# A hybrid attention encoder on one core: ACT's exponentials and DVE's map mixing stand in the half unit of their scores instead of one half unit later

## The chip, the core and the metric

The kernel runs on one core of a Trainium2 chip. Its engines are TensorE (PE), VectorE (DVE), ScalarE (ACT), GpSimd (POOL) and SyncE (SP), each with an instruction stream of its own, executed in order; they wait for each other by semaphores only. The metric is the time of one execution on the device in microseconds (us). Three runs of the kernel before the change took 1263.39, 1266.84 and 1264.66 us: median 1264.66.

## The reference

Two layers of an encoder on 256 tokens of width 1024, all in float32. Each layer is a token mixer and a channel mixer, both with a residual and a LayerNorm:

```python
for l in range(DEPTH):                       # DEPTH = 2
    mix = hybrid_mixer(x, w_in[l], w_out[l], beta_mix[l], ...)
    x = layer_norm(ALPHA * x + mix, ln1_g[l], ln1_b[l])
    f = swiglu(x, ...) if l % 2 == 0 else moe_swiglu(x, ...)   # top 2 of 8 experts
    x = layer_norm(ALPHA * x + f, ln2_g[l], ln2_b[l])
```

The mixer projects x to 3072 columns of q, k, v and splits them over three groups of heads:

```python
# A: 4 heads, differential: two score maps of depth 32 a head
p = softmax(q_i k_i^T * 32 ** -0.5); pd = p[0] - lam * p[1]; o = rms_norm(pd v)
# B: 6 heads, three dilated windows merged by their softmax denominators
# C: 6 heads, neighbourhoods on a 4 x 64 grid with a learned bias
y = (concat(A, B, C) * beta_mix) @ w_out
```

Groups A and B rotate part of q and k (rotary embedding).

## The kernel before

Every product with a weight is made in two parts: a float32 weight is split into `w_hi` (ACT rounds `raw`, `split_hi`, L642 to L644) and `w_lo` (DVE subtracts, `split_lo`, L913 to L915), and TensorE adds x_hi w_hi + x_lo w_hi + x_hi w_lo. Weights come in units of 1 MB (128 partitions x 2048), by SP's queue into a ring of 6 raw slots; a unit is split into a ring of 3 slots (`NH`), so the split of unit u+3 waits until TensorE has used unit u (`unit_used`).

In the mixer the 12 units u of `w_in` are the frame. A half unit (u, tt) is the product of one unit with one of the two tiles of 128 tokens (`column_half`, 12 matmuls). Two units of the same columns accumulate in PSUM bank 6 + tt, and ACT copies them out (`proj_copy`). The attention is threaded through the halves. It has 20 pairs a: 0 to 3 and 4 to 7 are the heads of group A (kind a) for query tiles 0 and 1, 8 to 13 are kind b, 14 to 19 kind c, two heads a pair. Tables give the half in which TensorE issues each step, behind the column piece and in this order: scores(a) (`SCORES_AT`), the transposes of the probabilities (`SLOT_AT`, as a rule pair a-2), the product with the values (`VALUES_AT`, pair a-3). Between them stand, for each pair:

- DVE `row_max` (L979 to L999): the negated row maximum; for kinds b and c first the scaled scores plus bias, to SBUF.
- ACT `exps` (L677 to L689): two exponentials with row sums.
- DVE `mix_maps` (L1001 to L1011), kind a only: normalise the two maps and combine them.
- ACT `prob_copy` (L691 to L700): the transposed probabilities from PSUM bank 4 to SBUF. The transposes of pair a wait for the copy of pair a-1 (`p_in`).

Before the change, `EXPS_AT` puts exps(a) and mix_maps(a) one half unit behind scores(a). `qk_group` transposes q and k (TensorE) and splits them (`qk_hi` on ACT, `qk_lo` on DVE). When the last value product of a segment is done, `squares`, `merge_a` (group A) or `merge` (B, C) on DVE read bank 5 (`o_read`, for which the next segment's first value product waits) and write the merged heads; `merged_group` transposes and splits these. After the units of `w_in` come the remaining pairs, threaded through the four units of `w_out` (`out_half`), and the first LayerNorm (`norm_sums`, `normalise`), which begins when the first output bank is done (`bank_done`). POOL raises the variance to the power -1/2 for each token tile (`inverse_roots`) and in layer 0 takes over one `w_lo` split between the two.

All orders on ACT and DVE are written out by hand in the loops at L741 to L784 and L1127 to L1188.

## Time and profile before

| | |
|---|---|
| median of three runs | 1264.66 us |
| the profiled execution | 1263.39 us, span 1261.4 us |
| TensorE busy | 1203.4 us (95%) |
| DVE, ACT, POOL busy | 904.0 (72%), 706.6 (56%), 46.0 us (4%) |
| moved by DMA | 300.13 MB, mean 238 GB/s |
| chain that ended last | PE 88%, DVE 4%, issue 2%, DMA 2%, POOL 2%, ACT 1% |

The span is the profiled execution from its first to its last instruction; all times of rows are microseconds from its start. The chain is followed back from the last instruction: at each step to what released it, or to the instruction before it on its engine. The first mixer's units run from about 10 to 113 us, its end and the norm to 156; layer 1's mixer begins at about 340.

### The profile page before, as it was taken

The numbers are of one execution on the slowest core, as the hardware profiler recorded it, in microseconds if no ns is written. First come the engines' busy times: TensorE is split into PE (matmuls) and PEld (weight loads), VectorE is DVE, ScalarE is ACT, GpSimd is POOL, SyncE is SP. The second block draws the span as 40 slices with busy tenths as digits, with TensorE's granted clock in tenths as the row PEclk, the third lists the DMA queues.
The fourth block names the chain that finished last, engine by engine and source line by source line (L and its number), as shares of the span: only waits on it lengthen the run. The fifth ranks groups of instructions, "written<-read, shape, count | busy, mean of one in ns | idle before, by whom it ended". The sixth has DMA issues, their size and how long they took to land.

```text
span 1261.4 us, 14966 instructions
## 1 busy us (share of the span) xinstructions
PE 1203.4 (95%) x5856; PEld 988.8 (78%) x5856; DVE 904.0 (72%) x844; ACT 706.6 (56%) x723; POOL 46.0 (4%) x45
## 2 busy tenths in 40 slices
PE   7999899999999994999999999999999999999993
PEld 6778788888777784888888888888888888878883
DVE  4886745454668665588898778878867788887673
ACT  4565344343355540676766565766666577766550
POOL 3000200000220000000000000000000000000000
PEclk9999999999999995899999999999999999999997
DMA  9933365555483001989988798988988799887850
GB/s 298 349 101 101 124 211 190 179 189 176 161 241 123 1 1 35 363 306 312 318 305 306 289 325 274 337 312 303 345 294 289 263 344 316 311 314 276 306 195 37
DMA packets 126788, 300.13 MB, mean 238 GB/s; under 512 B 4938, under 2 KB 7128, under 8 KB 126704
## 3 DMA queue, kind: packets, MB, share of 16 engines
q1 hardware_dynamic: 124304, 291.52, 66.3%
q0 software_dynamic: 2112, 6.87, 2.2%
q8 instruction: 51, 0.84, 0.3%
q10 hardware_dynamic: 288, 0.63, 0.1%
q14 instruction: 33, 0.27, 0.1%
HBM read 297.88 MB, written 1.12 MB: 237 GB/s over the span
## 4 chain that ended last, share of the span: by engine, by line
PE 88%; DVE 4%; issue 2%; DMA 2%; POOL 2%; ACT 1%; DVEq 0%; POOLq 0%; ACTq 0%
PE bank L1440 20%; PE bank L1441 20%; PE bank L1857 12%; PE bank L1498 11%; PE bank L1870 6%; PE bank L1526 5%; PE bank L1605 2%; PE bank L1714 2%; PE bank L1821 1%; PE bank L1699 1%; DMA raw<-in_w_in 1%; DVE w_lo L915 1%; PE bank L1837 1%; POOL rstd L605 1%; PE bank L1445 1%
## 5 line engine op out<-in xcount | busy, mean ns | idle before, releaser
L915 DVE TENSOR_TENSOR w_lo<-raw,w_hi 128x2048 fp32r<-128x2048 f32 x273 | 620.3, 2288 | 253.6 <-ACT w_hi L644 252.4
L644 ACT ACTIVATE w_hi<-raw 128x2048 fp32r<-128x2048 f32 x275 | 522.1, 1917 | 275.6 <-PE bank L1498 136.4
L1440 PE MATMUL bank<-w_hi,xT_hi 128*128 128x512 f32 (+1 forms) x832 | 326.5, 394 | 10.2 <-DVE xT_lo L927 3.5
L1441 PE MATMUL bank<-w_hi,xT_lo 128*128 128x512 f32 (+1 forms) x832 | 321.2, 388 | 0.0
L1440 PEld LDWEIGHTS bank<-w_hi,xT_hi 128*128 128x128 f32 x832 | 157.4, 189 | 42.5 <-issue 7.1
L1441 PEld LDWEIGHTS bank<-w_hi,xT_lo 128*128 128x128 f32 x832 | 157.4, 189 | 30.1
L1498 PE MATMUL bank<-w_lo,xT_hi 128*128 128x512 f32 (+1 forms) x640 | 168.0, 385 | 0.0
L1498 PEld LDWEIGHTS bank<-w_lo,xT_hi 128*128 128x128 f32 x640 | 117.6, 188 | 25.6 <-DVE w_lo L915 2.3
L1440 PE MATMUL bank<-w_hi,hT_hi 128*128 128x512 f32 x312 | 122.0, 391 | 2.0 <-issue 2.0
L1441 PE MATMUL bank<-w_hi,hT_lo 128*128 128x512 f32 x312 | 121.5, 389 | 0.0
L1857 PE MATMUL bank<-w_hi,xs 128*128 128x512 f32 x336 | 93.0, 398 | 0.0
L1857 PE MATMUL bank<-w_lo,xs 128*128 128x512 f32 x336 | 90.1, 390 | 0.0
L1526 PE MATMUL bank<-w_lo,hT_hi 128*128 128x512 f32 x312 | 83.4, 389 | 0.0
L1857 PEld LDWEIGHTS bank<-w_lo,xs 128*128 128x128 f32 x336 | 63.1, 188 | 13.6
L1857 PEld LDWEIGHTS bank<-w_hi,xs 128*128 128x128 f32 x336 | 61.0, 188 | 12.1
L1440 PEld LDWEIGHTS bank<-w_hi,hT_hi 128*128 128x128 f32 x312 | 58.6, 188 | 14.7 <-issue 2.6
L1526 PEld LDWEIGHTS bank<-w_lo,hT_hi 128*128 128x128 f32 x312 | 58.6, 188 | 12.2
L1441 PEld LDWEIGHTS bank<-w_hi,hT_lo 128*128 128x128 f32 x312 | 58.6, 188 | 12.0
L1605 PE MATMUL bank<-w_lo,xT_hi 128*128 128x512 f32 x192 | 51.6, 390 | 0.0
L605 POOL TENSOR_TENSOR rstd<-var_eps,tab 128x1 f32<-128x1 f32 x8 | 12.2, 1524 | 1073.3 <-DVE var_eps L1073 1073.3
L1870 PE MATMUL bank<-w_hi,hs 128*128 128x512 f32 x168 | 46.5, 398 | 0.0
L1870 PE MATMUL bank<-w_lo,hs 128*128 128x512 f32 x168 | 45.0, 390 | 0.0
(202 smaller groups left out, 1097.6 us busy)
## 6 DMA issues: line engine op xcount, KB each, us to landing
raw<-in_moe_w_gate SPq DMA_DIRECT2D x70, 1024.0 KB, 5.4
raw<-in_moe_w_up SPq DMA_DIRECT2D x70, 1024.0 KB, 5.6
raw<-in_moe_w_down SPq DMA_DIRECT2D x70, 1024.0 KB, 5.3
raw<-in_w_in SPq DMA_DIRECT2D x24, 1024.0 KB, 8.6
raw<-in_ffn_w_gate SPq DMA_DIRECT2D x11, 1024.0 KB, 5.1
raw<-in_ffn_w_up SPq DMA_DIRECT2D x11, 1024.0 KB, 5.1
raw<-in_ffn_w_down SPq DMA_DIRECT2D x11, 1024.0 KB, 4.9
raw<-in_w_out SPq DMA_DIRECT2D x8, 1024.0 KB, 5.6
```

What stands on the lines that cost most here:

```text
L605: nc.gpsimd.tensor_tensor(rstd[:, tt:tt + 1], var_eps[:, tt:tt + 1], const("minus_half")[:, 0:1], ALU.pow).then_inc(rstd_ready, 1)
L644: nc.scalar.activation(w_hi[:, n % NH, :], raw[:, n % NR, :], ACT.Copy).then_inc(hi_done, 1)
L915: nc.vector.tensor_tensor(w_lo[:, n % NH, :], raw[:, n % NR, :], w_hi[:, n % NH, :].bitcast(F32), ALU.subtract).then_inc(lo_done, 1)
L1440: nc.tensor.matmul(o, hi, wh, start=start, stop=False)
L1441: nc.tensor.matmul(o, lo, wh, start=False, stop=False)
L1445: nc.tensor.matmul(o, hi, wh, start=start, stop=False)
L1498: ins = nc.tensor.matmul(o, xh[:, kt, t], wl[:, k, :], start=False, stop=kt == KT - 1)
L1526: ins = nc.tensor.matmul(bank[:, banks[2 * tt + ch], :], xh[:, 2 * i + k, t], wl[:, 2 * k + ch, :], start=False, stop=i == last and k == 1)
L1605: ins = nc.tensor.matmul(o, xT_hi[:, kt, t], wl[:, k, :], start=False, stop=kt == KT - 1)
L1714: ins = nc.tensor.matmul(bank[:, 5, col:col + HD], probT[:, ga % 2, i * NT + kt, :], proj[:, kt, v0 + h * HD:v0 + (h + 1) * HD], start=(kt ...
L1857: ins = nc.tensor.matmul(bank[:, b, :], xs[:, kt, :], wv[:, k, :], start=kt == 0 and ready is None, stop=kt == KT - 1 and ready is not None)
L1870: ins = nc.tensor.matmul(bank[:, b0 + ch, :], hs[:, 2 * i + k, :], wv[:, 2 * k + ch, :], start=i == 0 and k == 0 and ready is None, stop=i ...
```

## The change

The table `EXPS_AT` is dropped: ACT's exps(a) and DVE's mix_maps(a) are issued in the half of scores(a), on ACT behind the copies of that half and ahead of the split, on DVE right behind row_max(a) and ahead of the split. `squares` and `merge_a` move half a unit or more earlier. The split of w_out's unit 2 moves to the last half of the frame on both engines, ahead of what followed. At the mixer's end, exps(16) and exps(17) go ahead of the copies of pairs 15 and of merged group 2, and on DVE the split of w_out's unit 3 goes ahead of merged group 3, and the next split behind merged group 4. POOL's split no longer waits for the first normalised tile. SP waits for the scratch of the bias one load earlier.

```diff
@@ -417,7 +417,6 @@
                    (9, 0): 8, (9, 1): 9, (10, 0): 10, (10, 1): 11, (11, 0): 12, (11, 1): 13}
         SCORES_AT = {(3, 1): 0, (4, 0): 1, (4, 1): 2, (5, 0): 3, (5, 1): 4, (6, 0): 5, (6, 1): 6, (7, 0): 7,
                      (8, 0): 8, (8, 1): 9, (9, 0): 10, (9, 1): 11, (10, 0): 12, (10, 1): 13, (11, 0): 14, (11, 1): 15}
-        EXPS_AT = {((2 * u + tt + 1) // 2, (tt + 1) % 2): a for (u, tt), a in SCORES_AT.items()}
         VALUES_AT = {(5, 0): 0, (5, 1): 1, (6, 0): 2, (6, 1): 3, (7, 0): 4, (7, 1): 5, (8, 0): 6, (8, 1): 7,
                      (9, 1): 8, (10, 0): 9, (10, 1): 10, (11, 0): 11, (11, 1): 12}
         QK_BEFORE = {(2, 1): (0, 1), (9, 1): (5,), (10, 0): (6,)}
@@ -498,7 +497,7 @@
                 for u in range(U_IN):
                     if l == 0 and u == 1:
                         load_tokens(1)
-                    if l == 0 and u == NH + 1:
+                    if l == 0 and u == NH:
                         sp.wait_ge(scratch_in, 32)
                     load(BASE_IN[l] + u, columns(w_in[l], u // 2, u % 2, 2, CW))
                 for u in range(U_OUT):
@@ -595,7 +594,6 @@
 
                 for tt in range(NT):
                     if tt == 1 and split is not None:
-                        pool.wait_ge(ln_done, ln * NT + 1)
                         pool.wait_ge(lo_done, split)
                         pool.wait_ge(hi_done, split + 1)
                         nc.gpsimd.tensor_tensor(w_lo[:, split % NH, :], raw[:, split % NR, :],
@@ -754,23 +752,21 @@
                             proj_copy(l, u, tt)
                         for k in QK_BEFORE.get((u, tt), ()):
                             qk_group(l, k)
-                        if (u, tt) in EXPS_AT:
-                            exps(l, EXPS_AT[u, tt])
                         if (u, tt) in SLOT_AT:
                             prob_copy(l, SLOT_AT[u, tt])
                         for k in QK_BEHIND.get((u, tt), ()):
                             qk_group(l, k)
+                        if (u, tt) in SCORES_AT:
+                            exps(l, SCORES_AT[u, tt])
                         if (u, tt) == (1, 1):
                             static_split(BASE_IN[l] + NH)
-                        if 0 < u < U_IN - 1 and tt == 1:
+                        if u > 0 and tt == 1:
                             static_split(BASE_IN[l] + u + NH)
-                exps(l, 15)
                 prob_copy(l, 14)
-                static_split(BASE_OUT[l] + 2)
+                exps(l, 16)
                 prob_copy(l, 15)
-                exps(l, 16)
+                exps(l, 17)
                 merged_group(l, 2)
-                exps(l, 17)
                 prob_copy(l, 16)
                 exps(l, 18)
                 prob_copy(l, 17)
@@ -1146,42 +1142,42 @@
                             qk_group(l, k)
                         if (u, tt) == (3, 0):
                             lambda_value(l)
-                        if (u, tt) in ((7, 0), (9, 0)):
-                            squares(l, 0 if u == 7 else 1)
+                        if (u, tt) in ((6, 1), (8, 1)):
+                            squares(l, 0 if u == 6 else 1)
                         if (u, tt) == (11, 0):
                             merge(l, 2)
                         if (u, tt) in SCORES_AT:
-                            row_max(l, SCORES_AT[u, tt])
-                        if EXPS_AT.get((u, tt), NG) < SEG_END[1]:
-                            mix_maps(l, EXPS_AT[u, tt])
+                            a = SCORES_AT[u, tt]
+                            row_max(l, a)
+                            if a < SEG_END[1]:
+                                mix_maps(l, a)
                         for k in QK_BEHIND.get((u, tt), ()):
                             qk_group(l, k)
-                        if (u, tt) in ((8, 0), (9, 1)):
-                            merge_a(l, 0 if u == 8 else 1)
-                        if (u, tt) == (5, 0):
-                            masked_bias(l)
+                        if (u, tt) in ((7, 0), (9, 0)):
+                            merge_a(l, 0 if u == 7 else 1)
                         if (u, tt) == (6, 0):
                             rotary(QB, HD, HD // 8, 2 * HB, "b", rope_b[:, :, 0], rope_b[:, :, 1], (l * IN_CHUNKS + 3) * NT)
-                        if 0 < u < U_IN - 1 and tt == 1:
+                        if u > 0 and tt == 1:
                             static_split(BASE_IN[l] + u + NH)
                         if (u, tt) == (2, 1):
                             dve.wait_ge(small_in, 48 + 16 * l)
                             if l == 0:
                                 split_router()
                             lambda_terms(l)
+                        if (u, tt) == (5, 0):
+                            masked_bias(l)
                 merge(l, 3)
-                static_split(BASE_OUT[l] + 2)
                 row_max(l, 16)
                 row_max(l, 17)
                 merged_group(l, 2)
                 row_max(l, 18)
                 row_max(l, 19)
                 merge(l, 4)
+                static_split(BASE_OUT[l] + NH)
                 merged_group(l, 3)
-                static_split(BASE_OUT[l] + NH)
                 merge(l, 5)
+                merged_group(l, 4)
                 static_split(BASE_OUT[l] + 1 + NH)
-                merged_group(l, 4)
                 norm_and_operand(2 * l, MIXED_BANKS, BASE_OUT[l] + U_OUT - 1, 2 * l + 1)
                 if l == 0:
                     n = gate_up(BASE_FFN, FFN_W, U_FFN_COL, 0, range(NT), static_split)
```

In the first rows DVE is shown from scores(3)'s row maximum to the split of unit 8, units (5,0) and (5,1), before and after. L986 and L987 are row_max, L1009 to L1011 mix_maps, L944 the masked bias, L915 the split (L982, L983, L1005 to L1007, L940, L911 after).

```order
L986 TENSOR_REDUCE neg_max<-bank 128x2 [waits score_psum]
L987 TENSOR_SCALAR neg_max<-neg_max 128x2 [waits dve_step]
L1009 RECIPROCAL rsum<-sums 128x2 [waits exp_done]
L1010 TENSOR_SCALAR soft<-soft,rsum,lam_neg 128x256 [waits dve_step]
L1011 SCALAR_TENSOR_TENSOR soft<-soft,rsum 128x256 [waits dve_step]
L944 TENSOR_TENSOR bias_c<-qk_lo,tab 128x2304 [waits toeplitz_in]
L986 TENSOR_REDUCE neg_max<-bank 128x2 [waits score_psum]
L987 TENSOR_SCALAR neg_max<-neg_max 128x2 [waits dve_step]
L1009 RECIPROCAL rsum<-sums 128x2 [waits exp_done]
L1010 TENSOR_SCALAR soft<-soft,rsum,lam_neg 128x256 [waits dve_step]
L1011 SCALAR_TENSOR_TENSOR soft<-soft,rsum 128x256 [waits dve_step]
L915 TENSOR_TENSOR w_lo<-raw,w_hi 128x2048 [waits hi_done]
```

```order
L982 TENSOR_REDUCE neg_max<-bank 128x2 [waits score_psum]
L983 TENSOR_SCALAR neg_max<-neg_max 128x2 [waits dve_step]
L1005 RECIPROCAL rsum<-sums 128x2 [waits exp_done]
L1006 TENSOR_SCALAR soft<-soft,rsum,lam_neg 128x256 [waits dve_step]
L1007 SCALAR_TENSOR_TENSOR soft<-soft,rsum 128x256 [waits dve_step]
L940 TENSOR_TENSOR bias_c<-qk_lo,tab 128x2304 [waits toeplitz_in]
L982 TENSOR_REDUCE neg_max<-bank 128x2 [waits score_psum]
L983 TENSOR_SCALAR neg_max<-neg_max 128x2 [waits dve_step]
L1005 RECIPROCAL rsum<-sums 128x2 [waits exp_done]
L1006 TENSOR_SCALAR soft<-soft,rsum,lam_neg 128x256 [waits dve_step]
L1007 SCALAR_TENSOR_TENSOR soft<-soft,rsum 128x256 [waits dve_step]
L911 TENSOR_TENSOR w_lo<-raw,w_hi 128x2048 [waits hi_done]
```

The rows read alike, but the mix that follows a row maximum is now that of the same pair: before, the three instructions behind row_max(4) are mix_maps(3), after, they are mix_maps(4). The masked bias keeps its place.

On ACT the same stretch, from the copy of the projection of (5,0) to the split of unit 8. L675 is proj_copy, L687 exps, L699 prob_copy, L644 the split (L673, L685, L697, L642 after).

```order
L675 ACTIVATE proj<-bank 128x512 [waits proj_psum]
L687 ACTIVATE soft,sums<-bank,neg_max 128x256 [waits p_psum,max_done]
L687 ACTIVATE soft,sums<-bank,neg_max 128x256
L699 ACTIVATE soft<-bank 128x256 [waits p_psum]
L675 ACTIVATE proj<-bank 128x512 [waits unit_used]
L687 ACTIVATE soft,sums<-bank,neg_max 128x256 [waits p_psum,max_done]
L687 ACTIVATE soft,sums<-bank,neg_max 128x256
L699 ACTIVATE soft<-bank 128x256 [waits pv_done,p_psum]
L644 ACTIVATE w_hi<-raw 128x2048 [waits unit_used,raw_in2]
```

```order
L673 ACTIVATE proj<-bank 128x512 [waits proj_psum]
L697 ACTIVATE soft<-bank 128x256 [waits p_psum]
L685 ACTIVATE soft,sums<-bank,neg_max 128x256 [waits p_psum,max_done]
L685 ACTIVATE soft,sums<-bank,neg_max 128x256
L673 ACTIVATE proj<-bank 128x512 [waits unit_used]
L697 ACTIVATE soft<-bank 128x256 [waits pv_done,p_psum]
L685 ACTIVATE soft,sums<-bank,neg_max 128x256 [waits p_psum,max_done]
L685 ACTIVATE soft,sums<-bank,neg_max 128x256
L642 ACTIVATE w_hi<-raw 128x2048 [waits unit_used,raw_in2]
```

exps stood ahead of prob_copy, and was that of the pair before; now it is behind it, and is that of the half's own scores, between prob_copy and the split.

At the mixer's end, DVE from merge(4) to the norm. L1050 to L1054 are merge, L937 merged_group, L1066 the first residual addition (L1046 to L1050, L933, L1062 after).

```order
L1051 TENSOR_TENSOR proj<-bank,rsum 128x384 [waits dve_step]
L1054 TENSOR_TENSOR proj<-proj,row 128x384 [waits o_read]
L937 TENSOR_TENSOR qk_lo<-bank,qk_hi 128x3x128 [waits m_hi]
L915 TENSOR_TENSOR w_lo<-raw,w_hi 128x2048 [waits hi_done]
L1050 RECIPROCAL rsum<-sums 128x6 [waits pv_done]
L1051 TENSOR_TENSOR proj<-bank,rsum 128x384 [waits dve_step]
L1054 TENSOR_TENSOR proj<-proj,row 128x384 [waits o_read]
L915 TENSOR_TENSOR w_lo<-raw,w_hi 128x2048 [waits hi_done]
L937 TENSOR_TENSOR qk_lo<-bank,qk_hi 128x3x128 [waits m_hi]
L1066 SCALAR_TENSOR_TENSOR xtok<-xtok,bank 128x512 [waits bank_done]
```

```order
L1047 TENSOR_TENSOR proj<-bank,rsum 128x384 [waits dve_step]
L1050 TENSOR_TENSOR proj<-proj,row 128x384 [waits o_read]
L911 TENSOR_TENSOR w_lo<-raw,w_hi 128x2048 [waits hi_done]
L933 TENSOR_TENSOR qk_lo<-bank,qk_hi 128x3x128 [waits m_hi]
L1046 RECIPROCAL rsum<-sums 128x6 [waits pv_done]
L1047 TENSOR_TENSOR proj<-bank,rsum 128x384 [waits dve_step]
L1050 TENSOR_TENSOR proj<-proj,row 128x384 [waits o_read]
L933 TENSOR_TENSOR qk_lo<-bank,qk_hi 128x3x128 [waits m_hi]
L911 TENSOR_TENSOR w_lo<-raw,w_hi 128x2048 [waits hi_done]
L1062 SCALAR_TENSOR_TENSOR xtok<-xtok,bank 128x512 [waits bank_done]
```

The first split has gone ahead of merged_group(3), the second behind merged_group(4) and directly ahead of the norm.

## Rows read from the trace of the kernel before

**Rows 1.** busy time by engine in the first mixer (busy us, instructions; clock, DMA share, GB/s).

```profile
31.00:146.00 115.00, 110.86 (x662) 89.30 (x660) 87.97 (x138) 64.69 (x137) 3.89 (x4) 1.00 0.51 171
```

**Rows 2.** what TensorE waited for, 31 to 160 us (total, times, longest).

```profile
PE bank L1440 <- ACT proj L675: 1.9, 1, 1.9
```

**Rows 3.** DVE in order of time (start, us, line, operation, [idle before <- releaser]).

```profile
37.84 0.69 DVE L986 TENSOR_REDUCE neg_max<-bank 128x2 f32<-128x512 f32 x1
...
47.58 2.29 DVE L915 TENSOR_TENSOR w_lo<-raw,w_hi 128x2048 fp32r<-128x2048 f32 x1 [0.65 <-ACT w_hi L644]
...
51.63 2.55 DVE L944 TENSOR_TENSOR bias_c<-qk_lo,tab 128x2304 f32<-128x2304 f32 x1
...
54.10 0.68 DVE L986 TENSOR_REDUCE neg_max<-bank 128x2 f32<-128x512 f32 x1
...
54.90 0.16 DVE L1009 RECIPROCAL rsum<-sums 128x2 f32<-128x2 f32 x1
...
55.94 2.29 DVE L915 TENSOR_TENSOR w_lo<-raw,w_hi 128x2048 fp32r<-128x2048 f32 x1
...
58.14 0.69 DVE L986 TENSOR_REDUCE neg_max<-bank 128x2 f32<-128x512 f32 x1
...
61.66 0.68 DVE L986 TENSOR_REDUCE neg_max<-bank 128x2 f32<-128x512 f32 x1
...
65.86 0.42 DVE L1024 COPY oa<-bank 128x256 f32<-128x256 f32 x1
...
67.31 0.68 DVE L986 TENSOR_REDUCE neg_max<-bank 128x2 f32<-128x512 f32 x1
...
71.44 0.17 DVE L1009 RECIPROCAL rsum<-sums 128x2 f32<-128x2 f32 x1 [2.20 <-ACT soft L687]
```

**Rows 4.** TensorE in order of time: scores(4), scores(6), value product of pair 4.

```profile
52.14 0.39 PE L1445 MATMUL bank<-qk_hi 32*128 32x256 f32 x2
...
60.40 0.39 PE L1445 MATMUL bank<-qk_hi 32*128 32x256 f32 x2
...
66.43 0.63 PE L1714 MATMUL bank<-proj,soft 128*128 128x64 f32 x4 [0.90 <-ACT soft L699]
```

**Rows 5.** ACT in order of time.

```profile
45.64 1.91 ACT L644 ACTIVATE w_hi<-raw 128x2048 fp32r<-128x2048 f32 x1
...
59.07 0.48 ACT L687 ACTIVATE soft<-bank,neg_max 128x256 f32<-128x256 f32 x1 [1.38 <-DVE neg_max L987]
...
70.40 0.47 ACT L687 ACTIVATE soft<-bank,neg_max 128x256 f32<-128x256 f32 x1
...
71.29 0.39 ACT L699 ACTIVATE soft<-bank 128x256 f32<-128x256 f32 x1
```

**Rows 6.** row max and exps of pair 8, kind b, in order of time.

```profile
76.70 0.68 DVE L998 SCALAR_TENSOR_TENSOR soft<-bank,tab 128x512 f32<-128x512 f32 x1
...
78.14 0.51 ACT L687 ACTIVATE soft<-soft,neg_max 128x256 f32<-128x256 f32 x1 [1.62 <-DVE neg_max L999]
```

**Rows 7.** ACT, TensorE, DVE in order of time: the mixer's end.

```profile
128.41 1.91 ACT L644 ACTIVATE w_hi<-raw 128x2048 fp32r<-128x2048 f32 x1
...
131.74 0.60 PE L1699 MATMUL bank<-tab,soft 128*128 128x128 f32 x4
...
137.84 0.56 DVE L937 TENSOR_TENSOR qk_lo<-bank,qk_hi 128x384 fp32r<-128x384 f32 x1
139.61 0.69 DVE L1066 SCALAR_TENSOR_TENSOR xtok<-xtok,bank 128x512 f32<-128x512 f32 x1 [1.21 <-PE bank L1631]
```

**Rows 8.** POOL in order of time: its split in the first norm.

```profile
145.86 4.59 POOL L601 TENSOR_TENSOR w_lo<-raw,w_hi 128x2048 fp32r<-128x2048 f32 x1 [1.48 <-DVE xtok L1085]
```

**Rows 9.** SP's longest wait, 0 to 60 us; then DMA queue 1, 0 to 14 us.

```profile
SPq L486 <- DMA rpb_scratch<-bias_c: 8.8, 1, 8.8
...
q1 hardware_dynamic: 1628, 3.73, 73.1%
```

**Rows 10.** granted clock in 40 slices; TensorE's first weight matmul after the routing.

```profile
PEclk9999999999999995899999999999999999999997
...
509.86 0.77 PE L1440 MATMUL bank<-w_hi,xT_hi 128*128 128x512 f32 x1
```

## Prediction

> **What bounds the kernel now.** I read the busy table, then the stretch of the first mixer, then what TensorE waited for in it, then the three instruction streams against each other. In the mixer [rows 1] TensorE is busy 110.9 of 115 us at full clock while DVE has 88 and ACT 65: TensorE bounds it. Its waits there are few: 1.9 us ahead of unit 4 [rows 2] and 0.9 us at the first value product of query tile 1 [rows 4]. The second is put down to ACT's prob copy, but that product also waits for `o_read`, which the `oa` copy of `squares` gives: it starts at 65.86 and takes 0.42 [rows 3], so 66.28, and TensorE goes on at 66.43. From the end of a wait's cause to TensorE's start I therefore take 0.15 us. Everything else on ACT and DVE hides. Layer 1 is the same code; its stretch begins 328.8 us later.
>
> A mixer half (u,tt) is a 12-matmul column piece, then scores(a), the transposes of pair a-2, the value product of a-3. From scores(4) to scores(6) is 60.40 - 52.14 = 8.26 us [rows 4], so 4.13 us a half while pairs are of kind a.
>
> **The change part by part.** Before, ACT's exps(a) and DVE's mix_maps(a) stand one half behind scores(a): their inputs are long there. After, both stand in the same half, ahead of ACT's split of unit u+3 and DVE's. Both engines take their instructions in order, so everything behind them now waits for a round trip. Its links:
> - row max start to exps start: 59.07 - 58.14 = 0.93 [rows 3, 5]; kind b and c: 78.14 - 76.70 = 1.44 [rows 6].
> - exps start to mix start: 71.44 - 70.40 = 1.04 [rows 3, 5].
> - mix start to DVE's next: 55.94 - 54.90 = 1.04 [rows 3].
> - exps start to ACT's next: 71.29 - 70.40 = 0.89 [rows 5].
> - split of hi to split of lo: 47.58 - 45.64 = 1.94; lo to DVE's next: 58.14 - 55.94 = 2.20 [rows 3, 5].
>
> A half without a split takes 0.93 + 1.04 + 1.04 = 3.01 from row max to row max; a half with one 0.93 + 0.89 + 1.94 + 2.20 = 5.96. Together 8.97 against TensorE's 8.26 a unit. Before, DVE did the same work with no link in it: 2 x 1.84 + 2.20 = 5.9 (54.10 to 55.94 is row max and mix without a wait). So the round trip becomes the longer cycle, by 0.7 us a unit, and what used to sit in DVE's spare time comes on top: masked_bias 2.47 (51.63 to 54.10), rotary 1.68 (58.14 to 61.66 is row max, mix and rotary: 3.52 - 1.84), squares 1.45 (65.86 to 67.31) [rows 3], merge_a about 1.3.
>
> The walk (R = start of a row max). R(0) 37.84 as now [rows 3]. R(1) = 37.84 + 5.97 = 43.8; R(2) 46.8; R(3) 52.8; its mix ends at 55.8, masked_bias at 58.3 = R(4), which is at 54.10 now. All of these are within what TensorE tolerates, since mix(a) is due two halves after scores(a). exps(4) then starts at 59.2, the hi split behind it at 60.1, and only behind that, at 61.9, prob copy(3). TensorE wants the transposes of pair 4 at 60.40 + 0.56 = 61.0, and they need copy(3) out of the same bank, landing at 62.3: **first wait, 1.4 us**. R(5) 64.3, rotary to 69.0, the squares copy lands at 69.4: the value product of pair 4 goes at 69.5 instead of 66.4 (delay 2.9; the 0.9 us of now is swallowed). R(6) 70.4, exps(6) 71.3, hi split 72.2, prob copy(5) done at 74.9: the transposes of pair 6, which TensorE reaches at 72.7, wait 2.3 (delay 5.4). R(7) 76.4, mix to 79.4, merge_a to 80.7, two qk_lo to 81.9: scores(8) want them and TensorE is there at 79.45: 2.5 more (delay 8.0).
>
> In kinds b and c mix_maps is gone and DVE waits only where it splits. From scores there: 1.44 + 1.0 + 1.94 + 2.2 = 6.6 us to DVE's next, against about 5.2 for a half of TensorE, and two halves to catch up in, so most of it hides; but what stands behind it is wanted by TensorE at once:
> - (10,0) waits for qk_lo(5), which sits behind exps(10) and the projection copy on ACT: it lands at 99.9, TensorE is there at 96.7: 3.3.
> - (10,1) waits for qk_lo(6), behind lo split 12: 2.1.
> - the value product of pair 11 waits for merge(2), behind lo split 13: 118.7, where TensorE is there at 116.8: 1.9, of which it waits 0.8 now for the same product; 1.1 more.
> - pair 14's product waits for merge(3), now behind lo split 14: 1.0.
> - merged_group(2) waits for prob copy(15), behind exps(16), behind row max(16), behind merge(3): 1.7.
>
> Sum of the delay before the tail: 8.0 - 0.5 (pair 8 finds a shorter half) + 3.3 + 2.1 + 1.1 + 1.0 + 1.7 = 16.7.
>
> **The tail.** merged_group(3) moves behind the lo split of unit 3 of w_out on DVE. TensorE's transposes of pair 19 start at 131.74 now without a wait [rows 7]; they need that group. The hi split begins at 128.41 plus delay, lo 1.94 later, the group 2.20 after that and ending 0.57 later, at 133.12; with 0.15, TensorE goes on at 133.27 plus delay, where it would at 131.9 (131.74, less the overlap of two matmuls): 1.4 us. And the lo split of the unit after moves from ahead of merged_group(4) to behind it. Now the group starts at 137.84, ends at 138.4, and DVE idles 1.2 us until the norm at 139.61 [rows 7]; 2.2 us of split in a hole of 1.2: 1.0 us. These two are 2.4 a layer; below nothing they can't go, since nothing is taken away there.
>
> **POOL.** The wait for `ln_done` in front of the split on POOL goes (layer 0 only, twice). It now starts at 145.86, just behind the normalised tile, and takes 4.59 [rows 8], and the second root follows it at 150.45. It can now start as soon as the first root is done, up to 1.4 earlier, and the gain is no more than that; but the root's own input comes just before the split ends, so I take 0.2, twice, 0.4. The bound on the other side: the split would overlap DVE's second normalising pass. DVE instructions that ran beside it (the residual adds of the second tile, 0.68) took what they take alone (0.69 at 139.61 [rows 7]). The Trainium skill (GPSIMD Engine Reference, the specification table) says POOL shares its SBUF interfaces with VectorE, with contention for instructions with two SBUF inputs, which that pass is; by it this edit would gain nothing, and the sum would be 0.4 us higher.
>
> **SP.** The wait for the small bias scratch moves one 1 MB load earlier, so unit 3 is asked for at 14.15 instead of about 5. SP waits 8.8 us there now [rows 9]. The loads ahead of it hold 4.2 MB; the SP queue had moved 3.73 MB by 14.0 [rows 9], so it is still at work when unit 3 joins it, and it joins behind the same bytes. I take nothing; the other end is one load's 2.6 us at 400 GB/s, if unit 3 is not prefetched; below nothing is excluded, as nothing gets ahead of it but its own scratch.
>
> **Sum.** A layer: 16.7 + 2.4 = 19.1. Two layers 38.2, POOL -0.4: +37.8 on the profiled execution's 1263.39 us (span 1261.4): 1301.2. The median shown is 1.3 higher, so 1302. Nothing after the mixers gets this back: the feed-forward is TensorE's, and the experts' weights are asked for only once the routing is known.
>
> **Rivals.**
> (A) The lag stays inside the slack. Between links TensorE's waits let DVE catch up, and a half's tolerance (about one half for exps, two for mix) may hold longer than my walk says, for R(1) to R(4) are late by only 1 to 4 us. Then only single waits remain: merge(2) behind its split (1.1), the tail (2.4), perhaps two qk groups (2 each): about 7 a layer, less 0.9 for the squares: 1264.7 + 12 = 1277. Against it: the cycle of 8.97 has every link from a row.
> (B) The clock falls. Waits of 2.3 to 3.3 us come four or five times a layer. Now a wait of 1.9 us [rows 2] leaves the granted clock at 1.00 over the whole stretch [rows 1]. It does fall, to the 1.2 GHz level, in the routing stage where TensorE has little to do (the 5 in slice 16), and the first 512-column matmul behind it takes 0.77 us [rows 10] where one takes 0.39 to 0.5 at 2.4 GHz. A half column of 12 matmuls then takes 12 x 0.43 instead of 12 x 0.23, 2.4 us more; with two to four falls over both layers, 5 to 10 us: 1309. The Trainium skill (TensorE: Matmul & The Clock Gate, "What's actually happening") says idleness throttles the array and sustained work releases it, which speaks for this rival where waits lie close together. In the trace waits alone have not done it.
> (C) Faster. The squares' copy comes half a unit earlier, so the 0.9 us wait of each layer goes, and POOL's 0.4: 1264.7 - 2.2 = 1262.5. It decides if DVE reaches the copy before TensorE ends the transposes of pair 5 at 65.5, and if the tail's 1.0 and 1.4 us are hidden. In my walk DVE is there at 69.0, 3.5 us too late; and the tail's hole of 1.2 us is in a row.
> (D) Nothing moves, the exps being done in the same order relative to their consumers: 1265. The instruction order excludes it almost.
>
> **How the numbers follow.** The forecast 0.70, its own range 1292 to 1310 (a layer's 19 is off by 4 if one or two links overlap or a wait more appears); A 0.11, B 0.12, C 0.04, D 0.03. Eight in ten: from 1280, which takes in the upper end of A, to 1314, which takes in most of B. 0.3% is 3.8 us, what a measurement here tells from no change. Faster 0.03, within 0.04, slower 0.93.
>
> **What would show it.** Right: TensorE waits of some 18 us a layer in the mixer, released by ACT's prob copies, DVE's qk_lo and merges; the `oa` copy of squares at about 69; row max(5) at about 64.3 instead of 58.14; the first residual add at about 158.7; POOL's split starting right behind the first root; unit 3's data still there before 26. Wrong: the transposes of pair 4 or 6 without a wait (A), a granted clock under 1.00 inside 31 to 165 (B), the end of the mixer before 150.

## The result, and the profile after

| | before | after |
|---|---|---|
| time, median of 4 runs | 1265.75 us (1263.39 to 1267.28) | 1317.79 us (1315.10 to 1321.93) |
| profiled execution: time, span, mean granted clock | 1263.39, 1261.4, 0.980 | 1320.99, 1319.1, 0.960 |
| first residual add, layer 0 | 139.61 | 164.10 |
| second mixer, from its first operand to its first residual add | 123.99 | 149.88 |

The ratio is 1.0416, with a 95% interval from 1.0378 to 1.0454: 52 us slower, where 37 were forecast (1302, range to 1314). The direction was right, the time lies outside the range.

TensorE's waits, 31 to 175 us of the kernel after (what it waited for; total, times, longest), which answer to [rows 2]:

```profile
PE bank L1450 <- DVE xtok L1081: 5.4, 1, 5.4
PE bank L1436 <- issue: 3.3, 1, 3.3
PE bank L1710 <- DVE proj L1047: 2.2, 1, 2.2
PE bank L1441 <- DVE qk_lo L928: 1.9, 1, 1.9
PE bank L1710 <- DVE oa L1020: 1.7, 1, 1.7
PE bank L1695 <- ACT soft L697: 1.5, 1, 1.5
PE bank L1656 <- ACT soft L697: 1.5, 1, 1.5
PE bank L1695 <- DVE qk_lo L933: 1.4, 1, 1.4
```

All but the first are waits that the prediction names (the 3.3 put down to "issue" is the one for qk_lo(5)). The first stands in the norm, and the prediction has nothing of it. One wait that it names is missing: that for qk_lo(6), 2.1 us. The row of the granted clock, in 40 slices of 33 us, which answers to [rows 10]:

```profile
PEclk9987989999999879689999999999999999999997
```

Before, the only 5 and 8 are those of the routing. Now the clock is low in slices 2 and 3, 5, and 13 to 14 as well. Closer, TensorE alone in the first mixer of the kernel after (window, length, busy us, instructions, clock, DMA share, GB/s), which answers to the 1.00 of [rows 1]:

```profile
68.00:75.00 7.00, 5.74 (x16) 0.57 0.05 19
...
80.00:90.00 10.00, 8.17 (x43) 0.83 0.39 126
...
100.00:106.00 6.00, 4.44 (x11) 0.50 0.30 117
...
120.00:126.00 6.00, 5.36 (x18) 0.51 0.51 175
```

So it is at 1.2 GHz in four stretches, and each begins right behind one of the waits: for `oa`, for qk_lo of scores(8), for qk_lo(5) at (10,0), for merge(2). The first of them, TensorE in order of time (start, us, line, operation, [idle before <- releaser]):

```profile
69.26 1.09 PE L1710 MATMUL bank<-proj,soft 128*128 128x64 f32 x4 [1.66 <-DVE oa L1020]
70.11 0.77 PE L1436 MATMUL bank<-w_hi,xT_hi 128*128 128x512 f32 x1
70.68 0.63 PE L1437 MATMUL bank<-w_hi,xT_lo 128*128 128x512 f32 x1
71.11 0.63 PE L1436 MATMUL bank<-w_hi,xT_hi 128*128 128x512 f32 x1
```

The matmuls of one column follow each other at 0.43 us, where they did at 0.23. A half column of 12 that runs wholly at the lower clock so takes 12 x 0.20 = 2.4 us more, as rival B had it; behind scores(8) only the first four or so run at it.

### The profile page after: what moved, and what is told of

Same layout as the page of the kernel before. It is cut to its first block, busy times and chain, and to the rows that moved or that the text cites. A ratio compares the mean times of both kernels' runs of the same rounds, so it can differ in the third digit from the quotient of the medians.

```text
span 1319.1 us, 14966 instructions
## 1 busy us (share of the span) xinstructions
PE 1229.5 (93%) x5856; PEld 1006.8 (76%) x5856; DVE 910.0 (69%) x844; ACT 707.0 (54%) x723; POOL 46.5 (4%) x45
## 4 chain that ended last, share of the span: by engine, by line
PE 79%; DVE 9%; ACT 4%; issue 3%; DMA 2%; POOL 1%; DVEq 0%; POOLq 0%; SPq 0%; ACTq 0%
PE bank L1436 18%; PE bank L1437 18%; PE bank L1853 12%; PE bank L1494 11%; PE bank L1866 6%; PE bank L1522 5%; DVE w_lo L911 3%; ACT w_hi L642 3%; ACT soft L685 1%; PE bank L1817 1%; PE bank L1710 1%; DMA raw<-in_w_in 1%; PE bank L1601 1%; PE bank L1833 1%; DVE neg_max L982 1%
## 5 line engine op out<-in xcount | busy, mean ns | idle before, releaser
L911 DVE TENSOR_TENSOR w_lo<-raw,w_hi 128x2048 fp32r<-128x2048 f32 x273 | 620.3, 2288 | 278.4 <-ACT w_hi L642 277.4
L642 ACT ACTIVATE w_hi<-raw 128x2048 fp32r<-128x2048 f32 x275 | 521.7, 1915 | 274.3 <-PE bank L1494 135.9
L1436 PE MATMUL bank<-w_hi,xT_hi 128*128 128x512 f32 (+1 forms) x832 | 334.8, 404 | 14.9 <-issue 7.1
L1437 PE MATMUL bank<-w_hi,xT_lo 128*128 128x512 f32 (+1 forms) x832 | 329.0, 397 | 0.0
L1436 PEld LDWEIGHTS bank<-w_hi,xT_hi 128*128 128x128 f32 x832 | 161.9, 195 | 48.8 <-issue 9.9
L1437 PEld LDWEIGHTS bank<-w_hi,xT_lo 128*128 128x128 f32 x832 | 162.0, 195 | 31.4
L1494 PEld LDWEIGHTS bank<-w_lo,xT_hi 128*128 128x128 f32 x640 | 118.6, 189 | 26.1 <-DVE w_lo L911 2.3
L1601 PE MATMUL bank<-w_lo,xT_hi 128*128 128x512 f32 x192 | 55.8, 416 | 0.0
L1601 PEld LDWEIGHTS bank<-w_lo,xT_hi 128*128 128x128 f32 x192 | 39.7, 207 | 9.4
```

What stands on the lines that cost most here:

```text
L642: nc.scalar.activation(w_hi[:, n % NH, :], raw[:, n % NR, :], ACT.Copy).then_inc(hi_done, 1)
L911: nc.vector.tensor_tensor(w_lo[:, n % NH, :], raw[:, n % NR, :], w_hi[:, n % NH, :].bitcast(F32), ALU.subtract).then_inc(lo_done, 1)
L1436: nc.tensor.matmul(o, hi, wh, start=start, stop=False)
L1437: nc.tensor.matmul(o, lo, wh, start=False, stop=False)
L1494: ins = nc.tensor.matmul(o, xh[:, kt, t], wl[:, k, :], start=False, stop=kt == KT - 1)
L1601: ins = nc.tensor.matmul(o, xT_hi[:, kt, t], wl[:, k, :], start=False, stop=kt == KT - 1)
```

## The experiments

Each is compared with runs of the kernel before on the same chip.

**The wait of POOL alone.** Kernel before with

```diff
                     if tt == 1 and split is not None:
-                        pool.wait_ge(ln_done, ln * NT + 1)
                         pool.wait_ge(lo_done, split)
```

> The kernel before with POOL's wait for ln_done taken out, nothing else. In the trace of the changed kernel POOL's w_lo began at 168.83, 0.15 ahead of DVE's second normalising pass (168.98), and that pass took 5.42 us instead of 1.29: it ended when POOL had. Theory R (a race for the memory, lost only if POOL starts first): here ACT's hi split for it ends at 144.76, after DVE's pass has begun at 144.49, so POOL starts behind DVE, the pass keeps its 1.3 us, and the time is the same or 0.2 to 0.4 lower: 1264.5 to 1266. Rival L (any overlap of the two stretches the pass): the pass takes 5 us in both norms of layer 0, 2 x 4.1 = 8 us more: about 1274. The forecast on record has -0.4.

Measured: 1266.59 against 1266.71, ratio 1.0001 [0.9990, 1.0011]. Not the 0.4 gained, and nothing lost. The first norm in order of time (ACT's split of the last weights' high part, DVE's pass over x, POOL's split of the low part):

```profile
147.29 1.92 ACT L643 ACTIVATE w_hi<-raw 128x2048 fp32r<-128x2048 f32 x1 [5.04 <-PE bank L1630]
148.93 1.28 DVE L1084 SCALAR_TENSOR_TENSOR xtok<-xtok,rstd,acc 128x1024 f32<-128x1024 f32 x1 [0.53 <-POOL rstd L604]
149.35 5.32 POOL L600 TENSOR_TENSOR w_lo<-raw,w_hi 128x2048 fp32r<-128x2048 f32 x1 [0.53 <-ACT w_hi L643]
```

The wait taken out was not the last one: POOL still waits for ACT's split (147.29 + 1.92 = 149.21) and starts 0.42 us behind DVE's pass. That pass takes 1.28 as ever, and POOL's own split 5.32 instead of 4.59 [rows 8].

**The wait of POOL put back.** Kernel after with that line in it again.

> The changed kernel with POOL's wait for ln_done put back, nothing else. In its first norm the second tile's transposed operand was 30.5 us later than before where the norm's start was 24.5 later; 4.1 of the 6.0 are the pass of 5.42 us, and the rest is TensorE at half clock behind the 5.4 us wait (its 12 matmuls at 0.43 instead of 0.23 us). Theory: both go, 1317.8 - 6 = 1312. Rival (the stretched pass is a symptom of the late kernel): the time stays at 1317 to 1318. The norm between the layers wasn't stretched (POOL waited for ACT's split there), so nothing is expected of it.

Measured: 1310.18, ratio 1.0352 [1.0334, 1.0370]: 7.6 us off the median of the kernel after (8.6, if each is set against its own runs of the kernel before). The same missing wait that is worth nothing in the kernel before costs 7 to 9 us in the one after. The first norm of the kernel after shows the place:

```profile
166.44 1.92 ACT L642 ACTIVATE w_hi<-raw 128x2048 fp32r<-128x2048 f32 x1 [5.04 <-PE bank L1627]
...
167.34 1.52 POOL L603 TENSOR_TENSOR rstd<-var_eps,tab 128x1 f32<-128x1 f32 x1 [75.50 <-DVE var_eps L1069]
168.83 4.49 POOL L599 TENSOR_TENSOR w_lo<-raw,w_hi 128x2048 fp32r<-128x2048 f32 x1
168.98 5.42 DVE L1081 SCALAR_TENSOR_TENSOR xtok<-xtok,rstd,acc 128x1024 f32<-128x1024 f32 x1 [0.52 <-POOL rstd L603]
174.46 1.97 PE L1450 MATMUL bank<-tab,xtok 128*128 128x128 f32 x8 [5.39 <-DVE xtok L1081]
```

ACT's split ends at 168.36, before the root does (168.86). So POOL goes straight on, 0.15 us ahead of DVE, and DVE's pass, which reads two tiles from SBUF as POOL's does, takes 5.42 us instead of 1.28: it ends 1.1 us behind POOL's split. TensorE waits 5.39 for it and then runs at half clock to 181.9. From there the norm ends 30.5 us later than before, where its start was 24.5 later: 6.0 lost, 4.1 of it in the pass. With the wait back, DVE's pass:

```profile
170.08 1.28 DVE L1082 SCALAR_TENSOR_TENSOR xtok<-xtok,rstd,acc 128x1024 f32<-128x1024 f32 x1 [0.52 <-POOL rstd L604]
```

**The core alone**: only exps and mix in the half of their scores, in the kernel before; squares, merge_a, bias, the last splits, POOL and SP as they were.

```diff
-                        if (u, tt) in EXPS_AT:
-                            exps(l, EXPS_AT[u, tt])
...
+                        if (u, tt) in SCORES_AT:
+                            exps(l, SCORES_AT[u, tt])
...
-                exps(l, 15)
...
-                        if EXPS_AT.get((u, tt), NG) < SEG_END[1]:
-                            mix_maps(l, EXPS_AT[u, tt])
+                        if SCORES_AT.get((u, tt), NG) < SEG_END[1]:
+                            mix_maps(l, SCORES_AT[u, tt])
```

> The kernel before with only the half of exps and mix_maps changed: both in the half of their scores, ahead of the split; squares, merge_a, the splits at the end of the mixer, POOL and SP as before. Theory (the round trip through the split is the long cycle; each layer loses 16.7 us by it and the clock some 5 more): 2 x 21 = 42, about 1307, with the granted clock at 0.50 in several stretches of each mixer, and the squares' copy later than 70 us, as it is now behind a split: 1305 to 1312. Rival (the loss comes from the tail, POOL and the moved squares): under 1280.

Measured: 1303.87, ratio 1.0298 [1.0280, 1.0315], 37.2 us, just under the 1305 to 1312 expected. Here the lag of the pairs of kind a comes out in one wait:

```profile
PE bank L1713 <- DVE oa L1023: 7.6, 1, 7.6
```

The `oa` copy is still in the half of scores(7), behind the round trip and DVE's split of the half before, and starts at 76.91; TensorE goes on with the value product of pair 4 at 77.48. In the kernel after it does at 69.26, since squares stand a half unit earlier there. The times don't show that as a saving: core alone and tail alone (below) add up to 37.2 + 4.5 = 41.7 us, and the kernel after with POOL's wait back, which has the squares moved as well, is 43.5 us above its runs of the kernel before.

**The tail alone**: DVE's two splits at the mixer's end, in the kernel before.

```diff
                 merge(l, 4)
-                merged_group(l, 3)
                 static_split(BASE_OUT[l] + NH)
+                merged_group(l, 3)
                 merge(l, 5)
-                static_split(BASE_OUT[l] + 1 + NH)
                 merged_group(l, 4)
+                static_split(BASE_OUT[l] + 1 + NH)
```

> The kernel before with only DVE's two splits at the mixer's end moved (the split of w_out's unit 3 ahead of merged group 3, the next one behind merged group 4). Theory, by the forecast: TensorE's transposes of pair 19 wait 1.4 us, the first residual addition starts 1.0 us later again: 2.4 a layer, 4.8 in all: 1270.5. Rival (hidden by slack in the value products): 1265.7.

Measured: 1271.17, ratio 1.0039 [1.0022, 1.0057], 4.5 us, where the step said 2 x 2.4 = 4.8. TensorE's waits up to 160 us hold the transposes of pair 19 at the size forecast:

```profile
PE bank L1699 <- DVE qk_lo L937: 1.4, 1, 1.4
```

The step's other term, 1.0 us at the first residual add, is there in layer 0 alone (the add stands 0.9 us later behind the same TensorE product). In layer 1 the split that was moved doesn't exist: `static_split` does nothing from the experts' weights on, and w_out's unit 3 is the last before them. The second mixer takes 475.63 - 350.07 = 125.56 us, 1.6 more than the 123.99 before, not 2.4:

```profile
350.07 1.28 DVE L1085 SCALAR_TENSOR_TENSOR xtok<-xtok,rstd,acc 128x1024 f32<-128x1024 f32 x1 [0.52 <-POOL rstd L605]
...
475.63 0.69 DVE L1066 SCALAR_TENSOR_TENSOR xtok<-xtok,bank 128x512 f32<-128x512 f32 x1 [1.22 <-PE bank L1631]
```

**The split ahead of the round trip**: kernel after, ACT's split ahead of exps and DVE's ahead of mix.

```diff
-                        if (u, tt) in SCORES_AT:
-                            exps(l, SCORES_AT[u, tt])
                         if (u, tt) == (1, 1):
                             static_split(BASE_IN[l] + NH)
                         if u > 0 and tt == 1:
                             static_split(BASE_IN[l] + u + NH)
+                        if (u, tt) in SCORES_AT:
+                            exps(l, SCORES_AT[u, tt])
...
                             row_max(l, a)
+                            if tt == 1 and a < SEG_END[1]:
+                                static_split(BASE_IN[l] + u + NH)
                             if a < SEG_END[1]:
                                 mix_maps(l, a)
...
-                        if u > 0 and tt == 1:
+                        if u > 0 and tt == 1 and SCORES_AT.get((u, tt), NG) >= SEG_END[1]:
                             static_split(BASE_IN[l] + u + NH)
```

> The changed kernel with the frame's split ahead of exps on ACT and ahead of mix_maps on DVE (kind a); exps and mix_maps stay in the half of their scores, and everything else is as changed. Theory (the split in series with the round trip makes the cycle): a half with a split becomes row max, lo split, mix: 0.8 + 1.9 (DVE waits for the hi split that ACT begins with) + 2.2 - 0.9 + 1.04, some 4.9, with 3.0 for the other half 7.9 a unit, under TensorE's 8.26. The lag doesn't build up; 15 to 20 of the about 24 us a layer go, the clock stays up, and the tail's 2.4 a layer and POOL's 6 stay: 1275 to 1285. Rival (the early exps themselves, in order ahead of the copies, are the cost): 1305 or more.

Measured: 1286.12, ratio 1.0158 [1.0142, 1.0175]. Of the 52 us, 32 go with the order of two instructions: the same exps, in the same half, cost much less when ACT's 1.9 us split no longer stands inside DVE's path from row max to mix. These 32 hold the waits and what the lower clock cost with them: here TensorE's clock is 1.00 from 60 to 149 us, and 0.94 from 31 to 60. POOL is ahead of DVE here too (5.43 us for the pass at 153.91).

**Work that nobody reads, to keep TensorE busy**: kernel after, 16 products of the identity ahead of the wait at (8,0), 28 ahead of the one at (10,0).

```diff
+            def filler(n, at):
+
+                for _ in range(n):
+                    nc.tensor.matmul(bank[:, 5, at:at + P], ident, ident, start=True, stop=True)
...
+                        if (u, tt) == (10, 0):
+                            filler(28, 384)
                         if u == 10:
...
+                        if (u, tt) == (8, 0):
+                            filler(16, 0)
                         if (u, tt) in SCORES_AT:
```

> The changed kernel with idle TensorE time filled: 16 matmuls of 128 columns (identity by identity, into a free part of bank 5) ahead of scores(8) in half (8,0), 28 ahead of the wait of half (10,0), in both layers; they compute nothing that is used. Each takes 0.11 us, so they fit the waits of 1.9 and 3.3 us. Theory C (the waits let the clock fall, and the column piece behind takes 12 x 0.43 instead of 12 x 0.23 us): the granted clock stays at 1.00 behind these two waits, and up to 2.4 us for each of four places comes back, less what a later wait takes: 1309 to 1315. Rival (the slower matmuls are hidden, since ACT and DVE set the pace): the clock stays up and the time stays at 1317 to 1318.

Measured: 1318.78, ratio 1.0417 [1.0396, 1.0439], no gain. The clock did stay at 1.00 from 80 to 120 us. But a product took 0.23 us, not 0.11, so the fillers lasted 3.7 and 6.5 us, longer than the waits of 1.9 and 3.3 that they were to fill. As a test of the time it is void.

**The same, half as much**: `filler(8, 0)` and `filler(14, 384)`.

> The kernel after, with matrix products of the identity that nobody reads in TensorE's queue ahead of two waits of each mixer: 8 of them at (8, 0), 14 at (10, 0). At the 0.23 us that one took in the run with 16 and 28, that is 1.8 and 3.2 us, about as long as the two waits of 1.9 and 3.3 us themselves. If the time beyond the forecast's sum comes from the clock behind those waits, the full clock behind the two places gives back up to 2 us at each, 2 to 8 us over both layers: 1309 to 1315. If the half clock costs nothing (TensorE would meet the same waits later anyway), the time stays that of the kernel after, 1317 to 1318.

Measured: 1317.39, ratio 1.0407 [1.0384, 1.0430]. By its time this speaks for the rival: no gain that can be told. The trace shows where a gain in one place goes. TensorE in the first mixer:

```profile
80.00:90.00 10.00, 9.59 (x65) 1.00 0.46 161
...
100.00:106.00 6.00, 5.95 (x40) 1.00 0.17 66
```

The clock is whole behind both places, and from the value product of pair 4 to that of pair 11 it takes 119.56 - 70.08 = 49.5 us, where the kernel after takes 120.64 - 69.26 = 51.4: 1.9 gained, where the clock of these two windows had been short by 0.17 x 10 + 0.50 x 6 = 4.7 us. For at (10,1) a wait that had been covered appears in its place:

```profile
107.99 0.47 PE L1436 MATMUL bank<-w_hi,xT_hi 128*128 128x512 f32 x1 [1.81 <-DVE qk_lo L928]
```

That is the qk_lo(6) wait of the prediction (2.1). In the kernel after TensorE, at half clock, came there late by itself. Time at half clock and time of waiting partly cover each other. In layer 1, where the clock still fell in parts, the mixer took 148.1 against 149.9.

**SP alone**: the wait for the bias scratch one load earlier, in the kernel before (`u == NH` for `u == NH + 1`).

> The kernel before with SP's wait for the scratch one load earlier, nothing else. Theory (unit 3 joins the same queue behind the same bytes): no change, 1265 to 1267.5; its data lands within 1 us of where it did (25.8). Rival: up to 2.6 us more.

Measured: 1266.97, ratio 1.0009 [1.0000, 1.0018]. Nothing that can be told from no change (the interval ends at 2.3 us). Unit 3's data is there in time as before: ACT's split of it begins at 25.67, before the edit at 25.78.

**Two edits taken the other way**: kernel before, with the squares of query tile 0 in (6,1) and merge(2) in (10,1), each ahead of DVE's split.

```diff
-                        if (u, tt) in ((7, 0), (9, 0)):
-                            squares(l, 0 if u == 7 else 1)
-                        if (u, tt) == (11, 0):
-                            merge(l, 2)
+                        if (u, tt) == (9, 0):
+                            squares(l, 1)
...
+                        if (u, tt) == (6, 1):
+                            squares(l, 0)
+                        if (u, tt) == (10, 1):
+                            merge(l, 2)
```

> The kernel before with DVE's squares of query tile 0 moved from the start of (7,0) to (6,1), ahead of the lo split there, and merge(2) from the start of (11,0) to (10,1), ahead of the lo split. Both use what the study has shown: what TensorE waits for must not stand behind a split. Before, TensorE waits 0.9 us for the squares' copy and 0.8 us for merge(2), in each layer; both gone is 3.4 us: 1263.3 against 1266.7, a ratio of 0.997. Rival: the split behind them comes late in turn, and there is no gain.

Measured: 1261.86, ratio 0.9966 [0.9953, 0.9980]. It is faster than both kernels, than the one before by 4 us. The waits of 0.9 for the first value product [rows 4] and 0.8 for merge(2) are gone in both layers; a new one of 0.4 stands in TensorE's list. So rival C's source of gain was real. The change moves squares too, but there the copy stands behind the round trip and starts at 68.70, not at 65.86 or earlier. Whether the move would pay inside the change without the round trip was not run.

**Tail and POOL together**: kernel before with both edits of the first and the fourth experiment. Each alone is measured above, so this tells whether the two only add.

> The kernel before, with two parts of the change: VectorE's two splits at the mixer's end, and POOL's wait for the first tokens' root taken out. Each alone gave +4.5 and 0 us. If it is the two together that let POOL start its split of the last weights beside its root, ahead of VectorE's pass over x (the early split of the last weights' high part by ScalarE lets it), then the pass is stretched from 1.28 to some 5.4 us in layer 0's first norm and the time is 1275 to 1278. If the parts only add, 1271. The trace tells: VectorE's pass of 1.28 or over 5 us, and POOL's start ahead of or behind it.

Measured: 1276.38, ratio 1.0075 [1.0054, 1.0095]: 10.3 us, where the parts sum to 4.5. The norm:

```profile
149.53 1.92 ACT L643 ACTIVATE w_hi<-raw 128x2048 fp32r<-128x2048 f32 x1 [5.04 <-PE bank L1630]
...
151.91 4.49 POOL L600 TENSOR_TENSOR w_lo<-raw,w_hi 128x2048 fp32r<-128x2048 f32 x1
152.06 5.43 DVE L1084 SCALAR_TENSOR_TENSOR xtok<-xtok,rstd,acc 128x1024 f32<-128x1024 f32 x1 [0.52 <-POOL rstd L604]
```

The 5.04 in brackets is how long ACT had been idle; its split begins as the TensorE product that it waits for ends (here 148.36 + 1.07 = 149.43, before 141.68 + 1.07 = 142.75 and ACT at 142.84). The residual add that starts the norm also waited for TensorE alone before [rows 7]; now it starts 0.9 us later than that product allows, at 147.19, as DVE first ends the split that was moved behind merged_group(4). So ACT's split begins 2.34 us behind the norm's first add (149.53 - 147.19) instead of 3.23 (142.84 - 139.61 before) and is ready before the root. The tail's edit opens the door, POOL's missing wait walks through it.

**The split first, and POOL and tail as before**: the kernel of the fifth experiment with POOL's wait back and DVE's two splits at the mixer's end in their old places.

> The kernel with the split of the next weights ahead of the exps on ScalarE and of the mix on VectorE, and besides POOL's wait for the first root and the order of VectorE's two splits at the mixer's end as in the kernel before. If the three effects are separate, 1286.1 less the 7.6 of POOL's wait and the 4.5 of the two splits: 1274. What is left above 1266 is then the price of exps half a chunk early without the split in TensorE's round trip. If the norm's loss is not given back as POOL is still first, 1281 or more.

Measured: 1275.13, ratio 1.0066 [1.0045, 1.0087], 1 us from the sum of the parts. What is left of the change (exps and mix in the half of their scores without a split between them, and the smaller moves, squares and ACT's order at the mixer's end among them) still costs 9 us; these were not told apart.

## Why the prediction was right and wrong, step by step

**The round trip: right, half by half.** DVE's row maxima of the kernel after stand where the walk put them (58.3, 64.3, 70.4 for the three here), as does the squares copy (end 69.4):

```profile
58.02 0.68 DVE L982 TENSOR_REDUCE neg_max<-bank 128x2 f32<-128x512 f32 x1
...
64.00 0.68 DVE L982 TENSOR_REDUCE neg_max<-bank 128x2 f32<-128x512 f32 x1
...
68.70 0.42 DVE L1020 COPY oa<-bank 128x256 f32<-128x256 f32 x1
...
70.14 0.68 DVE L982 TENSOR_REDUCE neg_max<-bank 128x2 f32<-128x512 f32 x1
```

R(1) to R(7) all lie 0.3 us before the forecast, as R(0), the first of the chain, came 0.4 earlier than in the kernel before: no half is off by more than 0.11. Rival A (the lag stays in the slack) is out by the first of TensorE's waits.

**The waits: right in place, most in size; two are gone.** Transposes of pair 4: 1.4 forecast, 1.54 measured. Value product of pair 4: 69.5 against 69.26. scores(8): 82.0 against 81.83, though the wait is 1.9 and not 2.5. qk_lo(5): 3.3 against 3.28. merge(3): 1.0 against 0.94. merged_group(2): 1.7 against 1.51. merge(2): 1.9 against 2.18. Gone are the transposes of pair 6 (2.3 forecast), where in layer 0 TensorE waits nothing, since the half clock of 70 to 75 us had made it late itself, and qk_lo(6) (2.1), for the same reason as the half fillers showed. Where the clock was full ahead of pair 6, in layer 1 of the kernel with POOL's wait back, the first is there:

```profile
429.78 0.41 PE L1696 MATMUL bank<-tab,soft 128*128 128x128 f32 x2 [2.07 <-ACT soft L698]
```

**The tail: right in layer 0, 1.0 too much in layer 1.** 1.4 and 1.0 forecast; 1.36 for pair 19 in the kernel after. The second term was counted twice, but layer 1 has no such split (the fourth experiment): 1.6 there. The 4.5 for both layers alone hide this, as the interval reaches from 2.8 to 7.2.

**The sum of a mixer: near where the clock nearly holds.** The second mixer of the kernel before (its first operand is ready when the pass at 344.52 is done, its residual add is the second row), then of the kernel after, then with POOL's wait back; its code is the same in the last two:

```profile
344.52 1.28 DVE L1085 SCALAR_TENSOR_TENSOR xtok<-xtok,rstd,acc 128x1024 f32<-128x1024 f32 x1 [0.52 <-POOL rstd L605]
...
468.51 0.69 DVE L1066 SCALAR_TENSOR_TENSOR xtok<-xtok,bank 128x512 f32<-128x512 f32 x1 [1.21 <-PE bank L1631]
```

```profile
374.93 1.28 DVE L1081 SCALAR_TENSOR_TENSOR xtok<-xtok,rstd,acc 128x1024 f32<-128x1024 f32 x1 [0.52 <-POOL rstd L603]
...
524.81 0.69 DVE L1062 SCALAR_TENSOR_TENSOR xtok<-xtok,bank 128x512 f32<-128x512 f32 x1 [1.22 <-PE bank L1627]
```

```profile
370.13 1.28 DVE L1082 SCALAR_TENSOR_TENSOR xtok<-xtok,rstd,acc 128x1024 f32<-128x1024 f32 x1 [0.52 <-POOL rstd L604]
...
513.34 0.69 DVE L1063 SCALAR_TENSOR_TENSOR xtok<-xtok,bank 128x512 f32<-128x512 f32 x1 [1.22 <-PE bank L1628]
```

That is 123.99, 149.88 and 143.21 us: 25.9 and 19.2 more than before, where the step says 19.1. That 19.2 meets 19.1 so closely is in part luck, as the 1.0 of the tail is missing and some time at half clock is in it. What differs between the last two is the clock. TensorE in these two mixers, the kernel after first (all windows left out, from 375 to 525 and from 370 to 513, stand at 1.00):

```profile
430.00:435.00 5.00, 4.34 (x16) 0.66 0.00 0
...
440.00:450.00 10.00, 8.38 (x39) 0.66 0.03 11
...
460.00:470.00 10.00, 7.43 (x30) 0.66 0.01 2
...
480.00:490.00 10.00, 7.97 (x30) 0.66 0.00 0
```

```profile
415.00:420.00 5.00, 3.44 (x18) 0.82 0.00 0
420.00:425.00 5.00, 4.03 (x20) 0.84 0.62 210
...
455.00:460.00 5.00, 5.00 (x18) 0.66 0.01 3
```

Of each window, twice what is missing to 1.00 was at half clock: 5 x 0.68 + 30 x 0.68 = 24 us in the first, some 7 us in the second. Waits of 3.3, 2.6 and 2.2 us stand in both lists; in the kernel after the clock fell behind each of them, in the other behind that of 3.3 and one of 1.5 only. The wait of 2.6 (scores(8)) shows the price. Up to it the two mixers agree: row max(8) starts 68.70 and 68.71 us behind the start of the pass, though the kernel after had been at half clock from 430 to 435. The next row maximum, behind the stretch of 440 to 450, does not:

```profile
451.66 0.69 DVE L994 SCALAR_TENSOR_TENSOR soft<-bank,tab 128x512 f32<-128x512 f32 x1
```

```profile
444.07 0.69 DVE L995 SCALAR_TENSOR_TENSOR soft<-bank,tab 128x512 f32<-128x512 f32 x1
```

That is 76.73 and 73.94: 2.8 us. Up to row max(15) 0.7 more come on (the other kernel had a stretch at half clock here too, from 455), and 3.2 behind it, with the stretch of 480 to 490. So one stretch cost nothing, as a wait would have stood in its place, and two cost about what the half clock takes.

**The clock: the first of two steps that failed.** The sum has no term for it. I took rival B as a case against the forecast, with a chance of 0.12, two to four falls and 1309 us. It was no rival: it comes with the round trip, whose waits bring it, and there were four falls in each mixer of the profiled execution. A wait of 1.9 us that did not lower the clock [rows 1, 2] was my only row, and I let it stand for four or five waits that follow each other. In the profiled execution the mixers lost 24.9 (164.10 - 139.61, and R(0) 0.4 earlier) and 25.9 us against 19.1, 5.8 + 6.8 = 12.6 more. I put these down to the clock, but they are remainders of the forecast and not measured by themselves: 6.7 of layer 1 are shown by the two mixers above; in layer 0 the stretch from R(0) to the residual add is itself uncertain by some 3 us (139.61 - 37.84 = 101.8 in the kernel before, 144.05 - 39.01 = 105.0 in the first experiment, whose mixer is the same). By the medians the remainder is less: 52.0 - 38.2 - 7.6 = 6.2. The Trainium skill (TensorE: Matmul & The Clock Gate, "What's actually happening") says that idleness throttles the array, and by the rows above that rule, cited for B, was the one to follow. That the lower clock costs time is shown by the two second mixers and, in part, by the 1.9 us of the half fillers, whose whole-kernel time did not move. I can't say which waits will lower it in a given execution.

**POOL: the second failed step, wrong in sign.** By the medians it is the larger one: with POOL's wait back the kernel takes 1310.18, inside the range. The step priced the missing wait at -0.4. Alone it is 0 (the first experiment), with the tail's edit 10.3 - 4.5 = 5.8, in this kernel 6.0 in the profiled norm and 7.6 by the medians. The step took the residual adds beside POOL's split as the measure for DVE's pass, but those read one operand from PSUM (0.68 both ways, 0.69 [rows 7]); the pass reads two tiles of SBUF. The step also took the root's end as the only thing that POOL's split waits for; it waits for ACT's split as well, and whether that is done first is decided by the tail. The Trainium skill (SBUF — State Buffer, "SBUF: two separate sides") says that POOL and a VectorE instruction with two SBUF inputs hold the shared ports for a whole instruction, and that whichever starts first makes the other wait. The trace agrees: POOL first by 0.15 us gives DVE's pass 5.42, DVE first by 0.42 leaves it at 1.28 and gives POOL's split 5.32. The sentence of the prediction on this (0.4 us at most) saw the contention and not its size.

**SP: right**, 1.0009 alone, within an interval that ends at 2.3 us.

**The account.** The profiled execution is 19.8 us above the 1301.2 of the sum: 12.6 the remainder of two mixers, which I put down to the clock, 6.4 the first norm (+6.0 for -0.4), 0.8 in the rest of the kernel. By experiments alone, each against its own runs of the kernel before, the core gives 37.2, the tail 4.5, POOL's wait in the kernel after 8.6 and SP 0.7: 51.0 of the 52.0 us.

## What to carry to other kernels

When an instruction is moved forward to where its input has only just been made, write down everything that stands behind it on its engine: a 1.9 us split inside the loop from VectorE to ScalarE and back made it the longer cycle, and that, with the lower clock that came with it, was 32 of the 52 us; the early exps without a split between them stood among the last 9. A wait that looks superfluous may be what keeps POOL behind a VectorE instruction with two SBUF inputs; see which wait is second to last, by how much, and which other edit shifts it. A term counted once a layer needs a look at whether each layer has the instruction. And where a change adds several waits of 2 to 3 us to a busy TensorE, as here, put a term for the lower clock into the forecast, less where the next wait would cover it.

## What the hardware showed that I had not expected

- A VectorE pass over 1024 columns took 5.42 us instead of 1.28, since POOL's split had started 0.15 us earlier. Five kernels with POOL first show 5.42 or 5.43, and the same pass takes 1.28 wherever DVE is first.
- TensorE's clock fell to 1.2 GHz behind waits of 1.7 to 3.3 us in a stage where it was otherwise busy, four times in each mixer of one execution. In another kernel with the same mixer code it stayed up in layer 1 behind the same waits of 2.6 and 2.2 us and was down for some 7 us in all.
- A float32 product of 128 by 128 with 128 columns took 0.24 us (14 of them 3.34), where eight transposes of such a tile take 1.09 at full clock.
